# Returned rows turned in two steps, one modulation chunk moved into the router's wait, and expert blocks of 104 places

### What is the reference?

```python
def _layer(x, mod, lp, ...):
    sh1, sc1, g1, sh2, sc2, g2 = mod          # Linear_l(SiLU(cond)): 12 chunks of 512 columns
    ...                                       
    x = x + g1 * (merged @ lp['w_out'])
    h2 = _rmsnorm(x, lp['norm2']) * (1 + sc2) + sh2
    x = x + g2 * _moe(h2, router_w, router_b, lp['w_gate_up'], lp['w_down'])

def _moe(h, router_w, router_b, w_gate_up, w_down):
    scores = sigmoid(t @ router_w)            # 384 tokens, 16 experts in 4 groups
    ...                                       # best group, then its top 2 experts
    g_, u_ = split(einsum('td,edf->tef', t, w_gate_up))
    act = silu(g_) * u_ * gates[..., None]
    return einsum('tef,efd->td', act, w_down)
```

### Which lines change?

The blocks of an expert have 104 places, and operations on blocks take 104 partitions or columns; the number of possible extra blocks rises from 5 to 7. Layer 1's modulation chunk 11 is loaded after the `wo` chunks and multiplied in the router's wait; its addition stands in the first expert, after the splits, as those of layer 0 now do. The turn of the gates into block places (`gates_by_slot`) stands after the first expert's gate/up products. Twelve transposes of returned rows go ahead of the wait for the third tile, and that tile's second pick has a semaphore of its own.

```diff
-CAP = 128
+CAP = 104
...
-            o += [(l, "rp0"), (l, "rp1"), (l, "ada11"), (l, "wo0"), (l, "wo1")]
+            o += [(l, "rp0"), (l, "rp1"), (l, "wo0"), (l, "wo1"), (l, "ada11")]
...
-ADA_AFTER = [{("ap", 7): (0, 11), ("rp", 3): (1, 0), ("rp", 7): (1, 1)}, {("rp", 7): (1, 11)}]
+ADA_AFTER = [{("ap", 7): (0, 11), ("rp", 3): (1, 0), ("rp", 7): (1, 1)}, {}]
...
-                 {("ap", 3): (1, 10), ("wo", 0): (1, 11)}]
+                 {("ap", 3): (1, 10)}]
+LATE_ADA = [[(1, 2), (1, 3)], [(1, 11)]]
+LATE_MODS_BY = [2, 3]
...
# TensorE
-                run_on(SB[1], 1 if l + 1 < DEPTH else 3)
+                if l + 1 == DEPTH:
+                    modulation(l, 11)
+                run_on(SB[1], 1)
...
-                pe.wait_ge(S("gates_placed"), l + 1)
-                for i in range(6):
-                    mm = pe.matmul(OB[0:CAP, 0:EVEN], hot_f[:, i, :], gate_b[:, i, :], start=(i == 0), stop=(i == 5),
-                                   skip_group_check=True)
-                mm.then_inc(S("gates_turned"), 1)
...
-                                pe.matmul(out[n], high[:, 2 * q + k, :], w[:, k, n * 512:(n + 1) * 512],
+                                pe.matmul(out[n][0:CAP, :], high[:, 2 * q + k, :], w[:, k, n * 512:(n + 1) * 512],
...
+                def gates_by_slot():
+                    pe.wait_ge(S("gates_placed"), l + 1)
+                    for i in range(6):
+                        mm = pe.matmul(OB[0:CAP, 0:EVEN], hot_f[:, i, :], gate_b[:, i, :], start=(i == 0), stop=(i == 5),
+                                       skip_group_check=True)
+                    mm.then_inc(S("gates_turned"), 1)
...
-                    if e == 0 and l + 1 < DEPTH:
-                        late_mod_sum(l + 1, 2)
-                        late_mod_sum(l + 1, 3)
+                    if e == 0:
+                        for layer, c in LATE_ADA[l]:
+                            late_mod_sum(layer, c)
+                        gates_by_slot()
+                        pe.wait_ge(S("slot_gates"), l + 1)
...
-                run_on(G[2], 2)
-                for g in range(6):
-                    rows_in(g)
+                run_on(G[2], 1)
+                pe.wait_ge(S("actT_low"), (l + 1) * NE)
+                pe.wait_ge(S("rows_combined"), l * TT + 2)
+                for g in range(6):
...
+                    rows_in(g, (0, 1))
+                pe.wait_ge(S("rows_combined"), (l + 1) * TT)
+                for g in range(6):
+                    rows_in(g, (2,))
...
# ScalarE
-                    ac.wait_ge(S(f"back{t}"), 32 * (l + 1))
+                    ac.wait_ge(S(f"back{t}"), 16 * (2 - t // 2) * (l + 1))
...
                 piece_high("gu0", 0)
                 piece_high("gu0", 1)
+                piece_high("gu0", 2)
+                if l + 1 == DEPTH:
+                    ada_copy(l, 11)
                 copy_x(0)
-                piece_high("gu0", 2)
...
# VectorE
-                for k in range(2, T // CAP):
+                for k in range(2, -(-T // CAP)):
...
                 piece_low("gu0", 0)
+                piece_low("gu0", 1)
                 ve.wait_ge(S("ids_turned"), l + 1)
...
-                ve.wait_ge(S("gates_turned"), l + 1)
-                ve.tensor_copy(slot_gate[:, :], OB[:, 0:EVEN]).then_inc(S("slot_gates"), 1)
-                piece_low("gu0", 1)
                 x_low(0)
...
                     silu(e)
-                    if e == 0 and l + 1 < DEPTH:
-                        late_mod_add(l + 1, 2)
-                        late_mod_add(l + 1, 3)
-                        ve.nop().then_inc(S("first_mods"), 2)
+                    if e == 0:
+                        ve.wait_ge(S("gates_turned"), l + 1)
+                        ve.tensor_copy(slot_gate[0:CAP, :], OB[0:CAP, 0:EVEN]).then_inc(S("slot_gates"), 1)
...
+                    if e == 0:
+                        for layer, c in LATE_ADA[l]:
+                            late_mod_add(layer, c)
+                    if e == 0 and l + 1 < DEPTH:
+                        ve.nop().then_inc(S("first_mods"), 2)
...
                     ve.wait_ge(S("rows_scaled"), l * TT + t + 1)
+                    if t == 2:
+                        ve.wait_ge(S("back2_second"), 16 * (l + 1))
```

More of the change, by code:

```diff
@@ L171, in gemm_order @@
         o.append((l, "logits", 0))
-        if l + 1 < DEPTH:
-            o += [(l + 1, "ada", c) for c in (2, 3)]
+        o += [(layer, "ada", c) for layer, c in LATE_ADA[l]]
     return o
@@ L189, in tran_order @@
                 o.append((l, "mod", 8 + i // 4))
-        o += [(l, "mod", 10), (l, "mod", 11)]
+        o.append((l, "mod", 10))
         if l + 1 < DEPTH:
+            o.append((l, "mod", 11))
             o += [(l + 1, "mod", c) for c in ADA_FIRST[0:2]]
@@ L276, in build @@
         num_b = con[:, 1193:1193 + BLOCKS]
-        num_c = con[:, 1193 + BLOCKS:1193 + BLOCKS + CAP]
-        sel_e = con[:, 1193 + BLOCKS + CAP:1193 + BLOCKS + CAP + NE]
+        num_p = con[:, 1193 + BLOCKS:1193 + BLOCKS + P]
+        num_c = num_p[:, 0:CAP]
+        sel_e = con[:, 1193 + BLOCKS + P:1193 + BLOCKS + P + NE]
         ones = sb("ones", [P, P])
@@ L332, in build @@
         act = grf[:, 2560:3072]
-        xgT = gaf[:, 0:1024].rearrange("p (k c) -> p k c", k=KT)
-        actT = gaf[:, 2048:2560].rearrange("p (k c) -> p k c", k=4)
+        xgT = gaf[:, 0:KT * CAP].rearrange("p (k c) -> p k c", k=KT)
+        actT = gaf[:, 2048:2048 + 4 * CAP].rearrange("p (k c) -> p k c", k=4)
         parts_r, qT_r, gr_r, hT_r = sb_r("parts"), sb_r("qT"), sb_r("gr"), sb_r("hT")
@@ L350, in build @@
         yo = [gbf[:, 0:1024], gbf[:, 1024:2048]]
-        xgT_high, xgT_low = (gaf_r[:, i * 1024:(i + 1) * 1024] for i in range(2))
-        actT_high, actT_low = (gaf_r[:, 2048 + i * 512:2560 + i * 512] for i in range(2))
+        xgT_high, xgT_low = (gaf_r[:, i * 1024:i * 1024 + 8 * CAP] for i in range(2))
+        actT_high, actT_low = (gaf_r[:, 2048 + i * 512:2048 + i * 512 + 4 * CAP] for i in range(2))
         by_k = lambda flat, k: flat.rearrange("p (k c) -> p k c", k=k)
@@ L591, in _ @@
                         for t in range(TT):
-                            sy.wait_ge(S(f"back{t}"), 32 * (l + 1))
+                            sy.wait_ge(S(f"back{t}"), 16 * (2 - t // 2) * (l + 1))
+                        sy.wait_ge(S("back2_second"), 16 * (l + 1))
             for t in range(TT):
@@ L736, in first_rows_of @@
                         if i == 0:
[L737 to L740, removed]
+                            pe.wait_ge(S("h_ready_p"), k + 1)
                             pe.wait_ge(S("h_ready_a"), k + 1)
@@ L789, in h_ready @@
                 def h_ready(k):
-                    pe.wait_ge(S("h_ready_p"), l * KT + k - 3)
+                    pe.wait_ge(S("h_ready_p"), l * KT + k + 1)
                     pe.wait_ge(S("h_ready_a"), l * KT + k + 1)
@@ L1041, in split_piece @@
                         for k in range(2):
-                            mm = pe.matmul(out[n], low[:, 2 * q + k, :], w_high[:, k, n * 512:(n + 1) * 512],
+                            mm = pe.matmul(out[n][0:CAP, :], low[:, 2 * q + k, :], w_high[:, k, n * 512:(n + 1) * 512],
                                            start=False, stop=(q == pieces - 1 and k == 1))
@@ L1056, in gu @@
                     if e == 0:
-                        done = G_AT[(l + 1, "ada", 3) if l + 1 < DEPTH else (l, "logits", 0)]
+                        layer, c = LATE_ADA[l][-1]
+                        done = G_AT[(layer, "ada", c)]
                         for b in range(2):
@@ L1065, in dn @@
                     n = l * NE + e
-                    if e == 0 and l + 1 < DEPTH:
-                        pe.wait_ge(S("late_mods_read"), 2)
+                    if e == 0:
+                        pe.wait_ge(S("late_mods_read"), LATE_MODS_BY[l])
                     if n >= 1 and e < NE - 1:
@@ L1116, in one_more @@
                             for part in (more_high, more_low):
-                                mm = pe.matmul(sum_banks[g][:, 0:T], part[:, g * P:(g + 1) * P], more_select,
+                                mm = pe.matmul(sum_banks[g][:, 0:T], part[0:CAP, g * P:(g + 1) * P], more_select[0:CAP, :],
                                                start=(part is more_high), stop=(part is more_low))
@@ L1126, in _, with rows_in @@
                 one_more(0)
[L1128 to L1138, removed]
+                def rows_in(g, ts):
+                    for t in ts:
                         pe.matmul(sum_banks[g][:, t * P:(t + 1) * P], yg[t][1][:, g * P:(g + 1) * P], ident,
@@ L1143, in spread @@
                     for part in (held_high[i], held_low[i]):
-                        mm = pe.matmul(sum_banks[g][:, 0:T], part[:, g * P:(g + 1) * P], select[i],
+                        mm = pe.matmul(sum_banks[g][:, 0:T], part[0:CAP, g * P:(g + 1) * P], select[i][0:CAP, :],
                                        start=False, stop=(last and part is held_low[i]), skip_group_check=True)
```

(64 more changed lines are left out.)

### What did one profiled run look like?

One profiled execution on the slowest core, in us unless ns is written; L12 is line 12 of the kernel. 1 busy time (PEld: TensorE's weight loads), 2 busy tenths in 40 slices (PEclk: granted clock), 3 DMA queues, 4 the chain that ended last, 5 costly groups with the idle time before them and its releaser, 6 DMA issues.

```text
span 1462.8 us, 19999 instructions
## 1 busy us (share of the span) xinstructions
PE 1425.7 (97%) x7623; PEld 1214.2 (83%) x7623; DVE 1157.5 (79%) x1773; ACT 872.2 (60%) x1123; POOL 217.3 (15%) x248
## 2 busy tenths in 40 slices
PE   7999999999999999999999999999999899999996
PEld 5799998898967888888779999998997688888885
DVE  4668679976558999999866766999664799999986
ACT  3334577832246777777643366877222577777774
POOL 0100134300411100000240003441022111000001
PEclk9999999999999999999999999999999999999999
DMA  9765532246478999999746553231433899999983
GB/s 350 253 213 207 180 109 69 88 151 230 172 277 316 404 410 407 407 406 397 280 175 238 209 195 121 83 109 62 173 116 142 331 382 415 412 408 409 408 326 131
DMA packets 132581, 371.98 MB, mean 254 GB/s; under 512 B 9216, under 2 KB 12800, under 8 KB 132480
## 3 DMA queue, kind: packets, MB, share of 16 engines
q1 hardware_dynamic: 116368, 327.34, 59.2%
q0 software_dynamic: 10144, 24.13, 4.6%
q10 hardware_dynamic: 5968, 19.16, 3.2%
HBM read 350.66 MB, written 19.94 MB: 253 GB/s over the span
## 4 chain that ended last, share of the span: by engine, by line
PE 75%; DVE 11%; ACT 5%; issue 4%; DMA 3%; POOL 2%; SPq 0%; POOLq 0%; DVEq 0%; ACTq 0%
PE bank L642 29%; PE bank L1036 20%; PE bank L1042 10%; PE bank L654 3%; PE bank L1008 2%; DVE ring_r L1727 2%; PE bank L747 1%; DMA expert_rows<-gb 1%; PE bank L677 1%; DMA tmp<-expert_rows,posu 1%; DMA ring<-in_w_ada 1%; PE bank L1079 1%; PE bank L1144 1%; PE bank L987 1%; PE bank L864 1%
## 5 line engine op out<-in xcount | busy, mean ns | idle before, releaser
L2120 DVE TENSOR_TENSOR spot_low<-spot,piece_high 128x2048 fp32r<-128x2048 f32 x192 | 433.7, 2287 | 33.1 <-ACT piece_high L1450 31.6
L1450 ACT ACTIVATE piece_high<-spot 128x2048 fp32r<-128x2048 f32 x192 | 366.7, 1917 | 45.2 <-PE bank L1042 42.8
L1036 PE MATMUL bank<-piece_high,ga_r 128*128 128x512 f32 x768 | 308.7, 402 | 2.9 <-DVE spot_low L2120 1.6
L1036 PE MATMUL bank<-spot_low,ga_r 128*128 128x512 f32 x768 | 301.7, 393 | 0.0
L1042 PE MATMUL bank<-piece_high,ga_r 128*128 128x512 f32 x768 | 211.0, 396 | 3.7 <-DVE ga_r L2126 3.7
L642 PE MATMUL bank<-parts_r,gb_r 128*128 128x384 f32 x704 | 213.3, 340 | 0.0
L642 PE MATMUL bank<-parts_r,ga_r 128*128 128x384 f32 x768 | 200.3, 342 | 0.7 <-DVE gb_r L1727 0.7
L1042 PEld LDWEIGHTS bank<-piece_high,ga_r 128*128 128x128 f32 x768 | 144.0, 188 | 39.2 <-DVE ga_r L2126 5.0
L1036 PEld LDWEIGHTS bank<-piece_high,ga_r 128*128 128x128 f32 x768 | 144.3, 188 | 36.2 <-DVE spot_low L2120 2.4
L1036 PEld LDWEIGHTS bank<-spot_low,ga_r 128*128 128x128 f32 x768 | 144.6, 188 | 30.7
L642 PEld LDWEIGHTS bank<-parts_r,ga_r 128*128 128x128 f32 x768 | 137.6, 188 | 6.1 <-issue 5.0
(11 more groups left out here) (372 smaller groups left out, 2468.6 us busy)
## 6 DMA issues: line engine op xcount, KB each, us to landing
spot<-in_w_gate_up SPq DMA_DIRECT2D x128, 1024.0 KB, 7.9
spot<-in_w_down SPq DMA_DIRECT2D x64, 1024.0 KB, 8.0
ring<-in_w_ada SPq DMA_DIRECT2D x24, 2048.0 KB, 7.9
ring<-in_w_in SPq DMA_DIRECT2D x21, 2048.0 KB, 7.9
expert_rows<-gb ACTq DMA_DIRECT2D x28, 512.0 KB, 7.1
ring<-in_w_attn_proj SPq DMA_DIRECT2D x4, 2048.0 KB, 8.1
ring<-in_w_rnn_proj SPq DMA_DIRECT2D x4, 2048.0 KB, 12.7
ring<-in_w_out SPq DMA_DIRECT2D x4, 2048.0 KB, 7.7
```

The lines of the kernel that those rows point to most:

```text
L1036: pe.matmul(out[n], high[:, 2 * q + k, :], w[:, k, n * 512:(n + 1) * 512], start=(q == 0 and k == 0 and i == 0), stop=False)
L1450: ac.activation(highs[p % HIGHS], spots[u], ACT.Copy).then_inc(S("piece_high"), 1)
L2120: ve.tensor_tensor(spots_low[u], spots[u], highs[p % HIGHS].bitcast(F32), ALU.subtract)\
```

### How fast was the old version?

| what | value |
|---|---|
| median of 3 runs | 1465.15 us (1463.81 to 1469.19) |
| profiled execution, its own time and its span | 1464.58 us, 1462.8 us |
| busy: TensorE, its weight loads, VectorE, ScalarE, GpSimd | 97%, 83%, 79%, 60%, 15% |
| chain that ended last: TensorE, VectorE, ScalarE, DMA, GpSimd | 75%, 11%, 5%, 3%, 2% |
| the same by line: L1036 and L1042 (expert weights) | 20%, 10% |
| the same: L654 (24 modulation chunks) | 3% |
| DMA | 371.98 MB, mean 254 GB/s, 404 to 410 GB/s in most slices of the expert stages |

### What did the forecast say?

The prediction took TensorE to set the pace in the expert stages. About 9.5 us from shorter blocks, 5.5 us net between router and first expert, 2 us for the chunk and 5 us at layer ends sum to 22 us: 1443 us, range 1434 to 1455.

### What happened to the run time?

Run time stayed within half a per cent, up by 0.46%.

The changed kernel takes 1471.93 us (median of 14 runs, 1469.0 to 1478.92) against 1465.06 us before (14 runs, 1462.65 to 1469.19). The ratio is 1.0046, 95% interval 1.0036 to 1.0057: slower by half a per cent, where 1443 us was forecast. The profiled execution has a span of 1471.1 us, and TensorE's granted clock is 0.997, where it was 0.998 before.

The account below looks back on a forecast made before the run.

Parts of the forecast that it names:

- smaller stores and gathers are off the path: Expert stages: storing and gathering 104 instead of 128 rows was taken not to affect the time; no gain counted.
- TensorE sets the pace of an expert at 18.07 us: Expert stages: waits run through TensorE's own instructions from one turn of activations to the next, without waiting for weight pieces.
- Shorter transposes: Each expert: 1.31 us of transposes shorten by 24 of 128 columns, so 0.25 us less per expert.
- the 72 weight matmuls: Each expert: blocks of 104 places leave them as they are, because they still stream 512 columns each.
- The block of the first expert: Making the first block, 5.62 us, shortens with the streamed places by 1.05 us.
- From router to the first activations: Gates' turn and a split leave TensorE's wait, modulation additions give way in layer 0; about 5.5 us net.
- The longer comparison: Router: three further small operations of about 0.2 us each take back 0.3 us per layer after the shorter comparison.
- Layer 1's modulation chunk: Moves from a busy stretch of TensorE to the router's wait: 1.8 us, with its sum about 2 us.
- The layers' ends: Scaling overlaps the last returned rows and twelve of eighteen turns go ahead: about 2.5 us per layer, 5 us.
- The strongest way to the other side: An expert exceeds 104 rows, so an extra block runs after the last expert, some 35 us; about 1478 us; slower 0.08.

### Why was the prediction wrong?

The main cause: gathering 104 instead of 128 rows per expert makes the DMA slower, not lighter. With the gathers alone put back to 128 rows the changed kernel takes 1447.7 us instead of 1471.9 us, and the kernel before, given only the shorter gathers, goes from 1464.5 to 1478.5 us. The slower packets hold up the weights, and TensorE waits for them in the later experts of each layer.

- The step that failed was the sentence that smaller stores and gathers are off the path. I counted them by bytes, as a small relief on DMA. The gathers' packets of 4 KB went from 159 to 234 ns in the median, and the weight packets beside them from 167 to 233 ns in the mean; the rate over layer 0's experts fell from 407 to 372 GB/s with all 16 engines busy in both. With stores of 128 rows and the short gathers left the time is 1468.6 us, so by the medians the stores are worth some 3 us, within overlapping intervals.
- Behind it stands a reading that I did not make: that TensorE sets the pace of an expert at 18.07 us is true, but the DMA engines were full as well, 101.8% of their time by the shares of the three queues that load weights, gather rows and store results. What slows them has little room: from the 33rd to the 88th weight piece of layer 0 a piece landed 2.8 to 6.2 us before ScalarE started on it, and in the changed kernel at most 0.7 us before. The chain showed one limit, and the second lay right behind it. The lead hid that for about seven experts of each layer; then the chain ran through the weight pieces, and 15 experts took 277.6 and 278.6 us instead of 271.9 and 270.9 us.
- Why a short gather is slow is open: the packets' records do not show which engine wrote which row. What the runs show is that 96, 104 and 112 rows all are slow beside 128 (213, 234 and 213 ns against 159 ns), and that filler packets are not the reason at 96 and 112 rows, which have none.
- Shorter transposes, put at about 0.25 us per expert: with gathers of 128 rows most intervals are 17.69 or 17.76 us instead of 18.05 or 18.07 us, 0.3 us, and so are several of the changed kernel's first experts. The size agrees in part by luck: by the starts of TensorE's instructions the transposes gave 0.2 us (1.15 to 0.95 us), and the 72 weight matmuls, which I had left unchanged, gave another 0.1 to 0.2 us (16.9 to 16.7 or 16.8 us). By stage, 15 experts of that kernel are 4.2 and 4.1 us shorter.
- A cost that I put at nothing: two more possible extra blocks to count. VectorE counts them (`count_more`) near each layer's third expert, in seven rounds of some 0.56 us instead of five, and TensorE then waits 1.0 us for a split on VectorE. The third interval from turn to turn takes 19.0 us with 104 places and whole gathers, and 18.1 or 18.2 us with 128 places and the same moved work.
- The block of the first expert, put at 1.05 us less per layer for 104 columns: nothing. Its 48 matmuls take 5.62 us as before, 117 ns each; their time did not go with the streamed columns.
- From router to the first activations, put at 5.5 us net for both layers with the first expert's share (the terms given, 2.5 us per layer and 1.5 us less 0.3 us per layer, add to 5.9 us): with blocks of 128 places and the moved work alone, 1.4 and 1.9 us less from the first block to the first turn of activations, and 0.6 us less to the second turn in each layer, 4.4 us together. The longer comparison, put at 0.3 us per layer, took nothing in layer 0's router and 0.4 us in layer 1's. Right in mechanism, somewhat less in size.
- Layer 1's modulation chunk, put at 2 us: 0.2 us in the changed kernel, 0.9 us with the gathers at 128 rows. The chunk's 1.9 us of matmuls had stood where TensorE waits for the merged rows in any case; without it, TensorE waits 1.4 us there, between the last projection group and the first of `w_out`.
- The layers' ends, put at 5 us: 1.3 and 1.4 us less in the changed kernel, 2.5 and 2.1 us less with gathers of 128 rows. Right in mechanism, and near in size where the gathers are whole. Layer 1's gain varies: with gathers of 112 rows its end took 31.6 us, no less than the 31.5 us before.
- The strongest way to the other side that I named, an extra block for an expert with more than 104 rows, did not happen: TensorE ran 768 matmuls of each of the three weight products, as before, and the time was found elsewhere. That 1472 us lies near the 1478 us given for this case is chance.

Without the slow gathers the kernel is at 1447.7 us, against 1443 us forecast: 17 of the 22 us that I summed up came. The blocks of 128 places with the moved work alone take 1456.2 us, so 8.3 us are the moved work's and 8.5 us those of the shorter blocks with whole gathers.

### What carries over to other kernels?

The chain of waits names one limit, and another can lie right behind it, as the DMA did here with its engines at 101.8% of their time; read the queues' shares too before calling a transfer off the path. Beside a full stream of weights, try an indirect gather with all 128 rows before one that is shorter for its bytes: here fetching 128 rows and computing on 104 was 24 us faster than fetching 104. Read the cost of a transfer by the time of its packets and of those beside it, and look at the later part of a long stage, since a lead of loaded tiles hides a slower supply at first, here for about seven experts of each layer.

### What did the runs show of the hardware that was not expected?

- An indirect gather of 128 rows takes 159 ns per 4 KB packet; of 112, 104 and 96 rows 213, 234 and 213 ns in layer 0's experts, and weight packets that start beside it take 217, 233 and 210 ns in the mean instead of 167 ns.
- A gather of 104 rows keeps its number of packets: the software queue has 10,144 in the run before and in the changed one. Packets under 512 B rise by 636 over the run: 24 fillers for each of 30 gathers, less 3 completions for each of 28 stores.
- A store of 104 rows has 13 completions instead of 16: its queue has 27 packets fewer for each of 28 stores, 5,212 instead of 5,968, which are 24 rows and 3 completions. Its packets stay at 159 ns in the median. That these are the completions of 13 of the 16 engines is an estimate from the counts, since the packets' records name no engine.
- TensorE's weight loads got shorter with 104 columns, 168 instead of 188 ns, and the 512-column matmuls beside them hardly did: 72 of them took 16.7 or 16.8 us by their starts instead of 16.9 us.
